# Expert output bias as one weighted sum per token in a hybrid attention, state-space and mixture-of-experts layer

### What is the reference?

```python
def moe_ffn(h, router_w, router_b, w1, b1, w2, b2):
    logits = (tok @ router_w + router_b).astype(jnp.float32)
    top_val, top_idx = lax.top_k(logits, TOP_K)
    weights = jax.nn.softmax(top_val, axis=-1)
    ...
    def expert_block(args):
        xb, e = args
        hid = xb @ w1[e] + b1[e]
        return clamped_swiglu(hid) @ w2[e] + b2[e]
    ...
    y = ybuf[dest] * sw[:, None].astype(ybuf.dtype)
    out = jax.ops.segment_sum(y, stok, num_segments=t_n)
...
x = x + moe_ffn(h, router_w[l], router_b[l], w1[l], b1[l], w2[l], b2[l])
```

### Which lines change?

The second bias is no longer added inside the experts. The rows of `b2` are loaded as float32, once for each of the four token tiles, into partitions 32t to 32t+31 of `b2_again`. After the routing table is written, VectorE sums the one-hot rows with the weights into `logit` (token by expert), TensorE transposes it, VectorE copies it to `b2_weight`, and eight float32 matmuls (32 rows deep, 128 x 512 out) make the weighted sums in PSUM banks 0 to 7. VectorE adds them to `resid` in four instructions. The first expert's turned rows (`rows(0)`) wait for these additions, as they use banks 4 and 5. The computation of `slot_i` and `wk_pass` moves behind the first `rows_lo`. The second bias's fetches, its two matmuls in each expert and the semaphores `bias2_in` and `y_done` go; ScalarE waits on `granule_used` instead. The early split of the biases into bf16 parts is 2048 wide and no longer 3072.

```diff
+        b2_weight = mask.rearrange("p t e -> p (t e)")
...
-        bias2 = u_plain[:, 6].bitcast(BF16)
+        b2_again = u_plain[:, 6:8].rearrange("p a b -> p (a b)")
...
-        bias_d = dram("bias_d", (NE, 3, 3072), BF16)
+        bias_d = dram("bias_d", (NE, 3, HID), BF16)
...
-        bfull = early(3072, parts=NE)
-        bpart = early(3, 3072, dt=BF16, parts=NE)
+        bfull = early(HID, parts=NE)
+        bpart = early(3, HID, dt=BF16, parts=NE)
...
-            sp.dma_start(bfull[:, 0:HID], b1[0]).then_inc(bias_raw_in, 16)
-            sp.dma_start(bfull[:, HID:3072], b2[0]).then_inc(bias_raw_in, 16)
+            sp.dma_start(bfull, b1[0]).then_inc(bias_raw_in, 16)
...
+            for t in range(TT):
+                sp.dma_start(b2_again[NE * t:NE * t + NE], b2[0]).then_inc(router_in, 16)
...
-            def bias_out(n, e):
-                act.dma_start(bias2[0:3], bias_d[e, :, HID:3072]).then_inc(bias2_in, 16)
-
...
                     if c == 3:
                         m = e + passes * NE
-                        act.wait_ge(y_done, m + 1)
-                        if not last:
-                            bias_out(0, e + 1)
+                        act.wait_ge(granule_used, g[0].n + 1)
                         act.wait_ge(y_saved, m * 16 + 16)
...
-            dve.wait_ge(router_in, 48)
+            dve.wait_ge(router_in, 16 * (3 + TT))
...
+            link(nc.vector.tensor_tensor(hotr, hot, bc(wk, [(1, TT * TOPK), (0, NE)]), ALU.mult))
+            nc.vector.tensor_reduce(logit, bc(hotr, [(TOPK * NE, TT), (1, NE), (NE, TOPK)]), AX.X,
+                                    ALU.add).then_inc(pick_ready, 1)
+            dve.wait_ge(pick_ready, 3)
             link(nc.vector.tensor_tensor(hotr, hot, bc(bank[:, 6, P:P + NE], [(0, TT * TOPK), (1, NE)]), ALU.mult))
             link(nc.vector.tensor_reduce(addr, hotr, AX.X, ALU.add))
-            nc.vector.tensor_tensor(slot_i, addr, rk[:, 2], ALU.add)
-
-            for b in range(NPASS):
-                link(nc.vector.scalar_tensor_tensor(out=wk_pass[:, b], in0=rk[:, 1], scalar=float(b),
-                                                    in1=wk.rearrange("p t k -> p (t k)"), op0=ALU.is_equal,
-                                                    op1=ALU.mult))
             dve.wait_ge(rank_psum, 2)
             link(nc.vector.tensor_reduce(longest[:, 0:1], bank[:, 2, 0:NE], AX.X, ALU.max))
             nc.vector.tensor_copy(flag_i, longest[:, 0:1]).then_inc(flag_ready, 1)
+            dve.wait_ge(table_psum, 2)
+            nc.vector.tensor_copy(b2_weight, bank[:, 7, 0:P]).then_inc(pick_ready, 1)
+            for t in range(TT):
+                dve.wait_ge(table_psum, 3 + t // 2)
+                b0 = (4, 6, 2, 0)[t]
+                nc.vector.tensor_tensor(resid[:, t], bank[:, b0:b0 + 2].rearrange("p a b -> p (a b)"), resid[:, t],
+                                        ALU.add).then_inc(b2_added, 1)
...
                 rows_lo(passes * NE)
+                if not later(passes):
+                    place_rows()
                 gate(base, 0)
...
+            pe.wait_ge(pick_ready, 3)
+            nc.tensor.transpose(bank[:, 7, 0:P], logit.rearrange("p t e -> p (t e)"), ident).then_inc(table_psum, 1)
+            pe.wait_ge(pick_ready, 4)
+            for t0 in (0, 2):
+                for h in range(2):
+                    for t in (t0, t0 + 1):
+                        own = slice(NE * t, NE * t + NE)
+                        m = nc.tensor.matmul(bank[:, (4, 6, 2, 0)[t] + h], b2_weight[own], b2_again[own, 512 * h:512 * h + 512],
+                                             start=True, stop=True)
+                m.then_inc(table_psum, 1)
+
             def rows(n):
 
                 pe.wait_ge(xg_in, n * 16 + 16)
+                if isinstance(n, int) and n == 0:
+                    pe.wait_ge(b2_added, TT)
...
-                                    c == 0 and j == 0, False)
+                                    c == 0 and j == 0, c == 3 and j == 1)
                 m.then_inc(granule_used, 1)
-                if c == 3:
-                    pe.wait_ge(bias2_in, expert * 16 + 16)
-                    for h in range(2):
-                        m = nc.tensor.matmul(bank[:, 2 + h], one3, bias2[:, 512 * h:512 * h + 512], start=False,
-                                             stop=True)
-                    m.then_inc(y_done, 1)
```

More of the change, by code:

```diff
@@ L187, in build @@
         bias1_in = [sem("bias1a_in"), sem("bias1b_in")]
-        bias2_in = sem("bias2_in")
+        b2_added = sem("b2_added")
         h_done, glu_ready, lin_ready, sig_done, act_ready = (
@@ L191, in build @@
         at_psum, at_hi, at_lo = sem("at_psum"), sem("at_hi"), sem("at_lo")
-        y_done, y_copied, y_saved = sem("y_done"), sem("y_copied"), sem("y_saved")
+        y_copied, y_saved = sem("y_copied"), sem("y_saved")
         comb_in = [sem(f"comb_in{i}") for i in range(8)]
@@ L960, in mixer_dve @@
                                     u_hi[:, 0, 0:256].bitcast(F32), ALU.subtract).then_inc(dtw_lo, 1)
-            dve.wait_ge(bias_raw_in, 32)
+            dve.wait_ge(bias_raw_in, 16)
             for q in range(2):
@@ L1595, in _ @@
             pool.wait_ge(merged_lo, KD)
-            nc.gpsimd.memset(u_plain[:, 2:4], 0.0)
-            nc.gpsimd.memset(u_plain[:, 6], 0.0).then_inc(one3_set, 1)
+            nc.gpsimd.memset(u_plain[:, 2:4], 0.0).then_inc(one3_set, 1)
             pool.wait_ge(h2t_psum, KD)
@@ L1712, in run @@
                 bias_half(passes * NE, 0, 1)
-                bias_out(passes * NE, 0)
                 rows_hi(passes * NE)
@@ L1857, in _, with place_rows @@
             nc.vector.tensor_copy(flag_i, longest[:, 0:1]).then_inc(flag_ready, 1)
+            dve.wait_ge(table_psum, 2)
[5 more added lines that the diff above has]
+                                        ALU.add).then_inc(b2_added, 1)
+            def place_rows():
+                nc.vector.tensor_tensor(slot_i, addr, rk[:, 2], ALU.add)
+                for b in range(NPASS):
+                    link(nc.vector.scalar_tensor_tensor(out=wk_pass[:, b], in0=rk[:, 1], scalar=float(b),
+                                                        in1=wk.rearrange("p t k -> p (t k)"), op0=ALU.is_equal,
+                                                        op1=ALU.mult))
             def gate(n, c, between=None):
@@ L1943, in _ @@
                 m.then_inc(h2t_psum, 1)
-            pe.wait_ge(router_in, 48)
+            pe.wait_ge(router_in, 16 * (3 + TT))
             for k in range(KD):
```

### Where does the old version spend its time?

One profiled execution on the slowest core, in us unless ns is written; L12 is line 12 of the kernel. 1 busy time (PEld: TensorE's weight loads), 2 busy tenths in 40 slices (PEclk: granted clock), 3 DMA queues, 4 the chain that ended last, 5 costly groups with the idle time before them and its releaser, 6 DMA issues.

```text
span 2165.5 us, 27277 instructions
## 1 busy us (share of the span) xinstructions
PE 2063.0 (95%) x9564; PEld 1644.2 (76%) x9564; DVE 1561.6 (72%) x1481; ACT 1266.3 (58%) x1312; POOL 339.6 (16%) x215
## 2 busy tenths in 40 slices
PE   7999999999999999879999999999999999999991
PEld 5888887777777778767777777777777777777771
DVE  5233335566666644359999999999999999999985
ACT  4344343265555542237777777777777777777761
POOL 0000000020321300001121212121212121212113
PEclk9999999899999999979999999999999999999995
DMA  7222222212220382439999999999999999999975
GB/s 232 90 78 69 68 98 98 98 59 73 83 79 15 131 285 83 172 120 370 362 365 367 355 363 362 371 356 364 357 363 355 369 360 368 361 356 373 365 259 200
DMA packets 236969, 522.45 MB, mean 241 GB/s; under 512 B 16663, under 2 KB 28239, under 8 KB 236848
## 3 DMA queue, kind: packets, MB, share of 16 engines
q1 hardware_dynamic: 222864, 489.60, 63.2%
q0 software_dynamic: 12944, 29.38, 3.6%
q10 hardware_dynamic: 1104, 2.69, 0.4%
HBM read 508.41 MB, written 30.51 MB: 249 GB/s over the span
## 4 chain that ended last, share of the span: by engine, by line
PE 84%; issue 5%; DVE 5%; ACT 3%; DMA 2%; POOL 1%; SPq 0%; POOLq 0%; DVEq 0%; ACTq 0%
PE bank L587 24%; PE bank L589 24%; PE bank L588 23%; DVE arena L1049 1%; PE bank L1350 1%; PE bank L2002 1%; PE bank L1462 1%; PE bank L1983 1%; PE bank L2009 1%; PE bank L1489 1%; ACT whi L569 1%; DVE wlo L574 1%; DMA yt_d<-arena 1%; PE bank L1319 1%; PE bank L1336 1%
## 5 line engine op out<-in xcount | busy, mean ns | idle before, releaser
L574 DVE TENSOR_TENSOR wlo<-raw,whi 128x2048 fp32r<-128x2048 f32 x316 | 722.6, 2299 | 163.9 <-ACT whi L569 158.8
L569 ACT ACTIVATE whi<-raw 128x2048 fp32r<-128x2048 f32 x316 | 603.1, 1913 | 82.9 <-PE bank L589 70.0
L587 PE MATMUL bank<-whi,t_hi 128*128 128x512 f32 x1312 | 529.3, 403 | 5.5 <-ACT arena L790 2.4
L589 PE MATMUL bank<-whi,t_lo 128*128 128x512 f32 x1312 | 512.4, 391 | 0.0
L588 PE MATMUL bank<-wlo,t_hi 128*128 128x512 f32 x1312 | 512.2, 390 | 0.0
L574 DVE TENSOR_TENSOR wlo<-t_plain,whi 128x2048 fp32r<-128x2048 f32 x128 | 292.8, 2289 | 53.8 <-ACT whi L569 53.8
L587 PEld LDWEIGHTS bank<-whi,t_hi 128*128 128x128 f32 x1312 | 254.7, 194 | 69.1 <-issue 17.0
L569 ACT ACTIVATE whi<-t_plain 128x2048 fp32r<-128x2048 f32 x128 | 245.6, 1920 | 92.4 <-PE bank L589 92.3
L589 PEld LDWEIGHTS bank<-whi,t_lo 128*128 128x128 f32 x1312 | 254.6, 194 | 50.2
L588 PEld LDWEIGHTS bank<-wlo,t_hi 128*128 128x128 f32 x1312 | 255.1, 194 | 47.2 <-issue 1.0
L587 PE MATMUL bank<-t_hi,whi 128*128 128x512 f32 x608 | 245.6, 404 | 1.8 <-DVE t_lo L955 1.8
(11 more groups left out here) (268 smaller groups left out, 2322.3 us busy)
## 6 DMA issues: line engine op xcount, KB each, us to landing
raw<-in_w_dram SPq DMA_DIRECT2D x256, 1024.0 KB, 6.6
t_plain<-in_w_dram SPq DMA_DIRECT2D x128, 1024.0 KB, 7.0
raw<-in_w_in_dram SPq DMA_DIRECT2D x42, 1024.0 KB, 5.2
raw<-in_w_branch_ssm_dram SPq DMA_DIRECT2D x8, 1024.0 KB, 12.5
raw<-in_w_in_dram SPq DMA_DIRECT2D x8, 512.0 KB, 5.3
yt_d<-arena SPq DMA_DIRECT2D x16, 256.0 KB, 2.2
arena<-yt_d SPq DMA_DIRECT2D x4, 1024.0 KB, 9.9
arena<-gate_d SPq DMA_DIRECT2D x2, 2048.0 KB, 10.8
```

The lines of the kernel that those rows point to most:

```text
L569: nc.scalar.activation(whi[:, g.slot], landing[g.raw], ACT.Copy).then_inc(hi_done, 1)
L574: nc.vector.tensor_tensor(wlo[:, g.slot], landing[g.raw], whi[:, g.slot].bitcast(F32), ALU.subtract).then_inc(lo_done, 1)
L587: nc.tensor.matmul(ps, a_hi, b_hi, start=start, stop=False)
L589: return nc.tensor.matmul(ps, a_lo, b_hi, start=False, stop=stop)
```

### What were the times without the change?

| what | value |
|---|---|
| median of 3 runs | 2171.98 us (2170.57 to 2174.56) |
| profiled execution, own time | 2167.39 us |
| its span | 2165.5 us |
| TensorE busy | 2063.0 us (95%), 9564 matmuls |
| VectorE busy | 1561.6 us (72%) |
| ScalarE busy | 1266.3 us (58%) |
| GpSimd busy | 339.6 us (16%) |
| chain that ended last | PE 84%, issue 5%, DVE 5%, ACT 3%, DMA 2%, POOL 1% |
| mean granted TensorE clock | 0.977 |
| second bias, matmuls (L2029) | 64, first at 1004.0 us, last at 2119.3 us |

### What happened to the run time?

Change in run time: -0.36%.

The changed kernel takes 2162.76 us (median of 13 runs, 2157.4 to 2166.72), the kernel before 2170.52 us beside it (13 runs, 2168.09 to 2174.56). The ratio is 0.9964 with a 95% interval of 0.9955 to 0.9973, so the change is worth about 7.8 us. The profiled execution of the changed kernel took 2162.40 us with a span of 2160.5 us.

The account below looks back on a forecast made before the run. TensorE was taken to bound the experts' stage, busy 400 of 400 us. A gain of 14.5 us less a 6 us loss before the experts gave -8.5 us: 2163.5 us forecast, range 2158.5 to 2169 us.

Parts of the forecast that it names:

- 14.5 us gained inside the experts: Experts' stage: removing two second-bias matmuls gives back 0.45 us per expert, 14.5 us over 32 experts, all on the path.
- The two issues of 0.227 us: Each expert's second-bias pair in TensorE's unbroken stream: three issues take 0.68 us, 0.227 us each; two are given back, 0.45 us.
- the smaller fetches and splits: Smaller early bias splits and fewer small fetches free engines that don't bound the kernel: gain of nothing.
- The strongest way to no gain: Experts' weight transfers: DMA queues at share 1.00, 361 GB/s, can't deliver faster; only the loss is left, about 2178 us.
- The loss at the hand-over: Between routing table and first expert: the new piece makes the turned rows start 7 to 10 us late, some 2 us coming back.
- the net term of 6 us: Between routing table and first expert: delay less what comes back, a net loss of 5 to 8 us, say 6.
- The eight float32 matmuls: Weighted sum before the first expert: one of 512 columns about 1.3 us, eight 6 to 10 us, at mean clock 0.73.
- The additions: Before the first expert's rows: two VectorE additions of 128 x 1024, 1.23 us each, come behind the last pair of matmuls.
- The clock: First expert: TensorE is kept at work, so its matmuls no longer begin at the low clock; some 2 us come back.

Follow-up runs that it names:

- run 128: Not a run number but a depth in rows: the changed kernel with the weighted sum's eight float32 matmuls 128 rows deep, not 32; 2165.08 us, single run.

### Why was the prediction right, and where its terms were off?

The prediction gave 2163.5 us, as 14.5 us gained inside the experts less 6 us lost in front of them. Measured were 2162.76 us, 7.8 us below the kernel before.

**The main cause: two matmuls per expert in a stream that never stops.** The prediction read from the experts' steady stage that TensorE sets its pace (400 of 400 us busy at a granted clock of 1.00, VectorE at 369), and took each expert's two matmuls of the second bias for 0.45 us of that stream. With these two matmuls alone taken out of the kernel before, it took 2155.71 us beside 2172.20 us, 16.5 us less by the medians and 14 to 22 us by the interval of the ratio (0.9901 to 0.9934), and the period of an expert went from 36.23 to 35.74 us. In the changed kernel it is 35.73 us. (The parts read from the traces, 16.0 us for the pairs less the 1.6 us at the end told below, give 14.4 us for that kernel, at the edge of this interval.) So a pair is worth 0.50 us and not 0.45, and 32 of them 16 us and not 14.5. The two issues of 0.227 us don't hold all of it; where the other 0.05 us lie was not located. A bias matmul, whose weights are zero but for three rows, costs at least the 0.227 us step of a matmul with full weights and the same 512 columns.

**The fetch was free.** The prediction put the smaller fetches and splits at nothing. With the second bias's matmuls and its fetch both taken out, the kernel took 2157.83 us, no less than the 2155.71 us with the fetch kept. The smaller splits alone were not tried.

**The strongest way to no gain was not taken.** The DMA queues showed a share of 1.00 at 361 GB/s, and the prediction kept open that they could give no more. They gave 366 GB/s, at a share still of 1.00, and in no trace did ScalarE wait for a landing in that stage; it waited for TensorE, ahead of its splits of the weights for 86.3 us in 800. The queue that issues the transfers itself waited for a free landing place for 631 of these 800 us. So a busy share of 1.00, with transfers that land after a median of 6.6 to 7 us, told that transfers were always in flight, and not that they were late. Where the queues' own limit lies was not tried.

**The loss at the hand-over was right in sum and wrong in its parts.** The forecast was 7 to 10 us of delay (its own terms add up to 6 to 10), 2 us of it given back. The trace shows 5.88 us of delay and nothing given back: the next stretch, from the first expert's turned rows to its output, became 0.38 us longer, which is inside its spread. Over five traces the new piece costs 5.8 to 6.2 us. With the two matmuls put back into the changed kernel, so that in the main only the hand-over differed from the kernel before, it took 2177.47 us beside 2172.20 us, 5.3 us more. That the net term of 6 us was met is luck, as three mis-sized parts cancelled:

- *The eight float32 matmuls.* They were priced one after the other, at 6 to 10 us, from products 128 rows deep. Each token tile's have 32 rows in a quarter of the array of their own, and those of the four tiles run side by side, four passes started within 0.04 us of each other: 3.58 us for sixteen passes. When the same block was run 128 rows deep it took 9.21 us, inside the forecast, with the granted clock at 1.00 for its last 5 us. So the price was that of another form of matmul. The Trainium skill, page "TensorE: Matmul & The Clock Gate", section "Measured speedup vs the span model", gives a speedup of 3.07 for four row tiles of 32 with 512 columns; here the ratio was 3.7, from an estimated 14.2 us and a measured 3.80 us at a granted clock of 0.50. The diff shows a quarter and banks of its own for each tile, but its loops put only two tiles next to each other; that all four start together, ahead of the program order, only the trace shows.
- *The additions.* Two of 1.23 us were counted behind the last matmul, as those of the first two tiles were to hide under the second pair. As all four tiles' matmuls finish together, within 0.02 us, nothing was left to hide under: the additions start at 952.96, 0.03 us after the block's end, and take 4.62 us in a row. With the matmuls 128 rows deep, whose pairs finish apart, they did come in two groups of 2.35 us. Running side by side saved 5.6 us (9.21 less 3.58) on the matmuls and put back 2.3 us on the additions.
- *The clock.* Work ahead of the experts was to leave TensorE at the high clock, worth 2 us. The eight matmuls end at 952.93, and then TensorE is idle for 4.80 us while VectorE adds; the granted clock falls to 0.50 at 955.97 and rises to 1.00 at 966.21. The rows and the first nine of the experts' matmuls again run at a granted clock of 0.50, which is 1.2 GHz (steps of 0.43 us from 962.65 to 966.06), as they did before the change (from 954.3 to 957.6). The Trainium skill says in the same page's section "What's actually happening" that the throttled clock is the default and activity releases it; this trace agrees, with 0.50 for the rows and the first matmuls behind the idle time, and 1.00 after TensorE has been at work again.

**A small loss that was not foreseen** is at the end. The last interval between ScalarE's copies of the experts' outputs grew from 26.73 to 27.37 us. It held the last two pairs of matmuls and not one, as a copy ahead of the last starts 1.86 us after its expert's last product whether its pair is there or not. Two pairs are worth 1.0 us elsewhere, so 1.6 us went there. The interval was 27.36 or 27.37 us in all four traces without the pairs, and 26.70 or 26.73 us in the two with them. In every trace TensorE has a stretch of about 3 us at a granted clock of 0.50 in the last steps. With the pairs that stretch fell ahead of a wait for the last granule's low part, where most of it was hidden (TensorE idle for 0.40 and 0.45 us there); without them it fell behind that wait (idle for 1.94 us, and behind it steps of 0.43 us). Why the low clock comes when it does was not tried.

So by the traces the outcome is 32 pairs of 0.50 us, 16.0 us, gained in the experts, less 5.88 + 0.38 us at the hand-over and 1.6 us at the end: 8.1 us, beside 7.8 us measured with an interval of 5.9 to 9.8. That these agree to 0.3 us is closer than the parts are known, as the same stretch of the hand-over took about 1.5 us more in one trace than in another of kernels that are the same there. The profiled executions alone show 5.0 us, as 1.92 us ahead of the mixer's end and 1.14 us behind the last copy went against the changed kernel in that one execution; the place of the mixer's end differed by up to 2.4 us among six profiled kernels that share its products. The prediction's sum of 8.5 us was close, in part by luck, because a gain taken 1.5 us too small, a loss at the hand-over near its size and a loss at the end that it left out came to nearly nothing together.

### What carries over to other kernels?

Where an engine's stream has no gap, an instruction costs its step however little it computes: here a matmul with three rows of weights cost as much as a full one. Look for work inside the repeated body that can be summed once outside it by linearity, as a bias under weights is. Price the piece that is moved in front of the loop by its whole chain and not by its matmuls alone: here 3.58 us of matmuls came with 3.9 us of preparation and 4.8 us of additions, at a point where the experts wait, and only the half of it that ran beside the gather was hidden. When matmuls of few rows sit in different quarters of the array, expect them to run together, across the program order too, and to finish together, which takes away the overlap with whatever reads them.

### What did the runs show of the hardware that was not expected?

- Eight float32 matmuls of 32 rows and 512 columns (sixteen passes) took 3.80 us at a granted clock of 0.50, the same columns at 128 rows 4.2 us at 0.50 and 5.0 us at 1.00. The shallow passes started four at a time, 0.04 us apart at most, though two of the four tiles stand behind the others in program order.
- A DMA busy share of 1.00 at 361 GB/s left room for 366 GB/s over 400 us, with no engine waiting for a landing.
- In the two traces with the pairs of matmuls a stretch of low clock at the end lay ahead of a wait, in the four without them behind it, and there that interval was 0.64 us longer in place of 1.0 us shorter.
